# Squares taken further ahead, a second staged norm tile, and a new order of the first loads and weight pairs

**Profiler page.** The page is one execution under the profiler, slowest core; times in us unless marked ns, Lnnn a source line. Parts: engine busy times, 40 slices in busy tenths (PEclk is TensorE's granted clock), DMA queues, the critical chain, the costliest instruction groups (busy, mean ns, idle before and its releaser), DMA issues.

```text
span 3137.3 us, 42789 instructions; the slowest of 8 cores (3112.0 to 3137.3 us)
## 1 busy us (share of the span) xinstructions
PE 2859.5 (91%) x16528; PEld 1356.8 (43%) x16528; DVE 1379.2 (44%) x2764; ACT 1280.5 (41%) x1792; POOL 74.6 (2%) x147
## 2 busy tenths in 40 slices
PE   3599997989999999999968999999999998999998
PEld 1244443434454444544423445444454443444443
DVE  2364314435455445344433645654535543432432
ACT  3311205334444556455244453554655524322211
POOL 1000000000000000000000000000000000000000
PEclk9799999999999999999989999999999999999999
DMA  9677585276935944563874334434335367336446
GB/s 205 123 152 162 117 214 192 92 218 128 171 122 118 162 142 104 119 155 102 253 218 138 95 97 125 117 109 143 93 113 175 128 228 250 121 109 204 150 125 210
DMA packets 142602, 470.76 MB, mean 150 GB/s; under 512 B 17376, under 2 KB 21216, under 8 KB 127712
## 3 DMA queue, kind: packets, MB, share of 16 engines
q1 hardware_dynamic: 126064, 399.80, 40.5%
q0 software_dynamic: 16336, 68.23, 14.8%
HBM read 452.83 MB, written 100.66 MB: 176 GB/s over the span
## 4 chain that ended last, share of the span: by engine, by line
PE 73%; DMA 11%; ACT 8%; DVE 5%; issue 2%; SPq 1%; POOL 0%; ACTq 0%; DVEq 0%; POOLq 0%
PE psall L127 73%; ACT pt L127 4%; DMA mixb<-h 2%; DMA wf<-wgu 1%; DMA xt<-h 1%; DMA h<-hst 1%; DMA accsb<-lamv 1%; DMA accsb<-pos 1%; ACT L127 1%; DMA h<-qk 1%; ACT mu L127 1%; ACT ftf L127 1%; DVE accsb L127 1%; SPq L127 1%; DVE mu L127 0%
## 5 line engine op out<-in xcount | busy, mean ns | idle before, releaser
L127 PE MATMUL psall<-uf,wf 128*128 128x512 bf16 x4224 | 1038.7, 385 | 28.6 <-ACT uf L127 15.8
L127 ACT ACTIVATE pt<-psall 128x1024 bf16<-128x1024 f32 (+3 forms) x520 | 452.7, 872 | 439.0 <-PE psall L127 438.1
L127 PEld LDWEIGHTS psall<-uf,wf 128*128 128x128 bf16 x4224 | 401.3, 99 | 455.8 <-issue 28.5
L127 PE MATMUL psall<-actf,wf 128*128 128x512 bf16 x2112 | 507.9, 380 | 1.2 <-DMA wf<-sdn 1.2
L127 ACT ACTIVATE ftf<-psall 128x512 f32<-128x512 f32 x352 | 210.0, 597 | 692.7 <-PE psall L127 681.8
L127 DVE SCALAR_TENSOR_TENSOR ftf<-ftf,psall 128x512 f32<-128x512 f32 x352 | 241.4, 686 | 490.9 <-ACT ftf L127 481.0
L127 PE MATMUL psall<-mixb,wf 128*128 128x512 bf16 x1408 | 328.4, 389 | 23.7 <-DVE ftf L127 11.4
L127 PE MATMUL psall<-mu,wm 128*128 128x512 bf16 (+2 forms) x1312 | 331.8, 383 | 12.8 <-ACT mu L127 11.3
L127 PEld LDWEIGHTS psall<-actf,wf 128*128 128x128 bf16 x2112 | 199.0, 98 | 207.9 <-issue 8.9
L127 DVE SCALAR_TENSOR_TENSOR hst<-psall,SC,hst 128x512 f32<-128x512 f32 x120 | 90.1, 751 | 439.2 <-PE psall L127 374.4
L127 PE MATMUL psall<-va,pt 128*128 128x129 bf16 x3264 | 268.2, 222 | 1.8 <-ACT pt L127 1.8
(11 more groups left out here) (107 smaller groups left out, 2004.4 us busy)
## 6 DMA issues: line engine op xcount, KB each, us to landing
wf<-sgu SPq DMA_DIRECT2D x242, 512.0 KB, 4.0
wf<-sdn SPq DMA_DIRECT2D x192, 352.0 KB, 4.0
h<-hst SPq DMA_DIRECT2D x120, 256.0 KB, 4.5
xt<-h SPq DMA_DIRECT2D x30, 1024.0 KB, 8.1
wm<-w_ada POOLq DMA_DIRECT2D x32, 512.0 KB, 10.6
hst<-xL SPq DMA_DIRECT2D x64, 256.0 KB, 5.5
mixb<-h SPq DMA_DIRECT2D x16, 1024.0 KB, 7.8
qk<-h SPq DMA_DIRECT2D x16, 1024.0 KB, 6.3
```

The costliest lines, as they stand in the source:

```text
L127: ins = getattr(eng, o.fn[0])(**o.fn[1])
```

**Starting point.**

| | us |
|---|---|
| time, median of 3 | 3141.22 (3134.78 to 3293.72) |
| profiled execution, its own time | 3139.14 |
| its span on the slowest core (core 3) | 3137.3 |
| span, fastest core | 3112.0 |
| TensorE busy | 2859.5 (91%) |
| VectorE busy | 1379.2 (44%) |
| ScalarE busy | 1280.5 (41%) |

**Task.**

```python
mod = (silu(c) @ w_ada + b_ada)            # 9 vectors per sequence
u = modulate(rmsnorm(h, ffn1_norm), sh1, sc1)
h = h + 0.5 * g1 * ((silu(u @ w_gate) * (u @ w_up)) @ w_down)        # 1024 -> 2816 -> 1024
u = modulate(rmsnorm(h, mix_norm), sh2, sc2)
h = h + g2 * hybrid_mixer(u)
u = modulate(rmsnorm(h, ffn2_norm), sh3, sc3)
h = h + 0.5 * g3 * swiglu(u, ffn2_w_gate, ffn2_w_up, ffn2_w_down)
return rmsnorm(h, final_norm)
# hybrid_mixer: u @ w_in splits into q, k, v of 4 differential heads (two softmax maps of 64 each,
# p0 - lam * p1, lam from four vectors of 64) and the latents cq (384), ckv (256), kr (32) of 4 MLA
# heads; latents are RMS-normed and projected up; RoPE; causal attention; norms; concat @ w_out
```

**Patch.**

- Start: the adaLN ring `wm` is switched off after its first four loads, and on again after 45 us of lane credit; tiles 1 and 2 are loaded after the matmuls of adaLN units 3 and 7; the lambda arithmetic is placed 40 instead of 8 credits behind its load.
- FFN groups of more than one tile run the first two weight pairs on each tile in turn, and the other nine pair by pair.
- Squares: `square_stats` keeps two squares ahead of their matmuls instead of one; the mixer's square buffers are four halves of the two `pt` tiles instead of one half of each; `btF` has three buffers; norms called with `split` take every second square, and some scalings, on VectorE.
- Mixer: tiles 0 and 1 are both loaded at the mixer's start, tile 1 into the part of `MU` that holds tiles 2 and 3 later; the lag before the squares is longer. Squares of the latents are issued behind their projections, and the last scaling is moved into the next tile. The first projection sweep yields 1.4 instead of 0.85, and `om_norm` is regrouped.

```diff
+W_PROJ0 = 1.4
...
-        btF = Rot([tile(f"btf{i}", [128, 512], BF16) for i in range(2)])
-        ptp = Rot([tile(f"pt{i}", [128, 1024], BF16) for i in range(2)])
-        sqM = Rot([(t[:, 0:512], tR) for t, tR in ptp.items])
+        btF = Rot([tile(f"btf{i}", [128, 512], BF16) for i in range(3)])
+        ptp = Rot([(sb(f"pt{i}", [128, 1024], BF16), [Res(f"pt{i}a"), Res(f"pt{i}b")]) for i in range(2)])
+        sqM = Rot([(t[:, h * 512:(h + 1) * 512], tR[h]) for h in range(2) for t, tR in ptp.items])
...
+        MUS = [(MU[:].bitcast(F32)[:, k * 1024 + 512:(k + 1) * 1024], muR[k * 4 + 2:k * 4 + 4]) for k in range(NK)]
...
+            o = S.dma("sp", r=[srcR[k] for k in ks] if srcR else [], w=[x for k in ks for x in pcs[k][1]], stream=f"{tag}{h}", out=out, in_=frm)
+            for q in after:
+                S._dep(o, q, "raw")
...
+        def square(ap, res, sqr, eng="act"):
+            sq = sqr.next()
+            if eng == "act":
+                I("act", "activation", r=res, w=[sq[1]], out=sq[0][:], in_=ap, func=AF.Square)
+            else:
+                I("dve", "tensor_tensor", r=res, w=[sq[1]], out=sq[0][:], in0=ap, in1=ap, op=ALU.mult)
+            return sq
...
-        def square_stats(pcs, sqr, bank):
-            prev = None
+        def square_stats(pcs, sqr, bank, split=False):
+
+            live = []
             n = len(pcs)
             for k, (ap, res) in enumerate(pcs):
-                sq = sqr.next()
-                I("act", "activation", r=res, w=[sq[1]], out=sq[0][:], in_=ap, func=AF.Square)
-                if prev is not None:
-                    stat_mm(bank, prev, k - 1, n)
-                prev = sq
+                live.append(square(ap, res, sqr, "dve" if split and k % 2 else "act"))
+                if k > 1:
+                    stat_mm(bank, live.pop(0), k - 2, n)
                 yield
-            stat_mm(bank, prev, n - 1, n)
-            yield
+            while live:
+                stat_mm(bank, live.pop(0), n - len(live) - 1, n)
+                yield
...
-                if src is not None and ("pre", key, h) not in flags:
+                if src is not None and ("pre", key, h) not in flags and not (key[0] == "mu" and key[2] == 0):
                     load_half(pcs, src, srcR, tag, h)
-            for _ in range(lag):
+            if ("pre", key, 0) in flags and ("pre", key, 1) in flags:
+                lag = min(lag, 4)
+            for _ in range(lag + (6 if lag > 4 and dense[0] else 0)):
                 yield 0
...
+            lead = 2 if len(tiles) > 1 else 0
+            for j, ti in [(j, ti) for ti in range(len(tiles)) for j in range(lead)] + [(j, ti) for j in range(lead, 11) for ti in range(len(tiles))]:
+                yield from unit(j, ti)
...
+                pcs, tag = (MUS, "MUS") if tt == 1 else (MIXP, "MIX")
+                nt = {0: 2, 2: 3}.get(tt)
...
+                                      functools.partial(there, tt), lambda: True, ("mu", s, tt), 14, nxt, True))
+            for tt, pcs, tag in ((0, MIXP, "MIX"), (1, MUS, "MUS")):
+                assert there(tt)
+                for h in range(2):
+                    load_half(pcs, hD[0][s, tt], hR[0][s][tt], tag, h)
+            flags.add(("pre", ("mu", s, 1), 0))
+            flags.add(("pre", ("mu", s, 1), 1))
...
-                            yield W_PROJ
+                            yield W_PROJ if a else W_PROJ0
...
-            yield 8.0
+            yield 40.0
...
         def lane_m():
+            yield 45.0
+            wm.on = True
+            wm.pump()
             yield 30.0
...
+        wm.on = False
         for j in range(8):
             if j < 4:
                 ada_unit(j, wm, WM, WMR)
             else:
                 ada_unit(j, wf, WF, WFR)
-            if j == 1:
-                load_tile(QKP, xL[0, 1], None, "QK", [modR])
-            if j == 4:
-                load_tile(MUP, xL[0, 2], None, "MU", [modR])
-                while next(start_norms[1]) is not None:
-                    pass
+            if j == 3:
+                load_tile(QKP, xL[0, 1], None, "QK", [S.ops["pe"][-1]])
+            if j == 7:
+                load_tile(MUP, xL[0, 2], None, "MU", [S.ops["pe"][-1]])
```

**Outcome.** New time over old: 0.9769, so faster.

The kernel after takes 3065.91 us (median of 4 runs, 3060.28 to 3130.63) against 3138.0 us of the kernel before on the same chip: a ratio of 0.9769, 95% interval 0.9748 to 0.979, so about 72 us or 2.3% less. The profiled execution took 3066.18 us. A few executions in which one die ran at a lower clock are left out of all ratios, though not of the medians.

The account below looks back on a forecast made before the run. The prediction took TensorE to bound the kernel, so only its 278 us of idle time and the lower clock's cost could be won. Its terms, 35 + 28 + 7 = 70 us off 3141 us, gave 3071 us, range 3035 to 3115.

Parts of the forecast that it names:

- 7 elsewhere: Latents' and output norms' earlier squares and the third FFN square buffer: perhaps 7 us, with no profile row read for them alone.
- TensorE's idle time, and what the lower clock costs, is all that can be won: Whole kernel: TensorE is busy 2859.5 of 3137.3 us, leaving 278 us idle plus the cost of lower clock after idling.
- The start's 35 us: First 240 us: TensorE waits 41.8 us for squares and 15.8 us for the first scaled tile; 35 of these 57.6 us go.
- The change places the lambda arithmetic much later: Start: VectorE, working in order, stands at the late lambda load while first tiles' norms wait; moving the arithmetic later helps.
- the terms were added: Whole kernel: 35 us in the start, 28 in the mixers and 7 elsewhere make 70 us off 3141 us.
- the change loads tiles 1 and 2 later: Start: tiles 1 and 2 are now loaded later, one reason for taking only 35 of 57.6 us.
- the first FFN weight still land at about 52 us: Start: the first FFN weight lands only at about 52 us, one reason for taking only 35 of 57.6 us.
- The mixers' 28 us: Mixer starts: four 20 us windows hold 36.8 us idle; two tiles loaded ahead, longer lag and four square buffers remove about 28.
- The other side: Attention: larger credits use FFN work earlier, leaving less to fill waits; position loads still stop VectorE; time about 3150 us.

**Why the prediction was right in its time and wrong about the start.**

The forecast was 3071 us, added up from 35 us in the start, 28 in the mixers and 7 elsewhere, and the kernel took 3065.91 us against 3138.0, a ratio of 0.9769 (0.9748 to 0.979).

**The main cause, outright.** The time fell because norms no longer hold up TensorE, in two places. In the mixers, loading the second norm tile into a place of its own, with a longer lag and more FFN work in the first sweep, is worth about 35 us: with all the rest of the change but the start's ordering kept, the kernel took 3068.0 us with that staging and 3103.5 us without. How this divides between the place, the lag and the added FFN work was not tried. In the start, putting the first tiles' squares ahead of the mixer lane's waiting instructions is worth about 20 us: the kernel before took 22 us less (ratio 0.9929) when the mixer lane was merely held back until the three norms had been placed, and 19 us less (0.9939) when only some scalings moved to VectorE, which saved four steps of the generated order and so put the third tile's squares ahead of the mixer lane. The rest was not taken apart by a run: the kernel after without the start's ordering and without the staging still took 31.5 us less than the kernel before by the medians (3103.5 against 3135.0) and 36 by the ratio (0.9884), so some 10 to 15 us beyond the start's 20 belong to the remaining edits, for which the prediction had 7. In the last FFN stage TensorE's 15.9 us of waits for squares are gone; the latents' earlier squares and the regrouped output norm may have a share.

**TensorE's idle time, and what the lower clock costs, is all that can be won.** Right: 56 of the 73 us between the spans are idle time, and the mean granted clock of the slowest core rose from 0.975 to 0.980.

**The start's 35 us.** The size was right for the parts named: the later tile loads, the held adaLN weights, the two weight pairs on tile 0 and the later lambdas together took 34.5 us from the kernel before by the medians (3107.45 against 3141.95) and 39 by the ratio (0.9876). Two steps failed.

The first failed step is "The change places the lambda arithmetic much later". It does not: with 40 instead of 8 credits behind the lambda load, every engine's instructions have the same order, and the kernel took 3140.54 us against 3141.95. Credits count only while the FFN lane has work; in the start it is blocked by norms, and the mixer lane steps on regardless. That VectorE stands at that load is right: 14.2 us in the kernel before, with TensorE's longest wait for a square, 14.7 us, behind it. What this load alone costs was not tried; holding back the whole mixer lane, with its adaLN units and position loads, won 22 us.

The second failed step is that the terms were added: the start's 35 us were booked to the ordering parts alone. In the change they are worth nothing measurable on top of the rest: without all four the kernel took 3068.0 us (ratio 0.9754, 0.9676 to 0.9831), with them 3065.91 (0.9769). The norms' own edits already put the squares ahead of the mixer lane, and both ways remove the same waits: the first FFN stage ends at 468.3 us without the four parts and at 463.6 us with them. With them the FFN begins 20 us earlier (49.0 against 69.0 us) and gives most of it back: the stage is 414.6 instead of 399.3 us long, with 11.7 us of waits for the adaLN weights that were held back and 6.2 us for FFN weights. That the sum came out within 5 us is luck in this respect: the start was counted once, under the wrong heading, and the norm edits' gain in the start was not counted; and the start's 35 us, too many for the 20 that the norm edits win there, make up for mixers and other norms counted too low.

Two smaller readings were off. The prediction said that the change loads tiles 1 and 2 later; they are issued at 27.4 and 46.9 us, against 28.1 and 46.6 before. And it had the first FFN weight still land at about 52 us; the FFN's matmuls on it began at 49.0 us. What it did not see is why the FFN began so late: the bias adds of the adaLN units waited 17.9 and 8.4 us for tile loads that were marked as readers of the result they write. Changing only these loads, and no longer placing tile 1's norm between the adaLN units, started the FFN at 48.1 instead of 66.2 us. It made the kernel slower, 3163.88 us (ratio 1.0064), since the blocked FFN lane then let the mixer lane's waits in front of tile 1: up to 18.6 us for adaLN weights on TensorE, and 28.8 us for the lambda load on VectorE.

**The mixers' 28 us.** Two tiles loaded ahead and a longer lag were to keep TensorE from waiting for the first squares. Right in the wait that goes, and somewhat small in size: about 35 us, the added FFN work included. TensorE's wait for the first square of mixers 0 and 1 was 10.1 and 15.3 us before and is 1.1 and 7.4 us in the kernel after; in the two kernels without the start's ordering it was nil and 6.2 us with the staging, and 9.2 and 11.1 us without. Its waits for the squares and exponentials in `pt` fell from 101.6 to 55.6 us over the run. But it is not won where the prediction read it. The 28 us were taken from 36.8 us of idle time in four windows of 20 us at the mixers' starts. There only 11.5 us went, since waits for weights came in, 9.5 us for a down weight at mixer 1 and 5.4 us for a stored weight at mixer 0, and the mixers' stages became 1.6 and 13.5 us shorter. The rest of the 35 us lies outside these windows, and was not traced to single waits.

**The other side.** Attention did get less to fill its waits, as the prediction feared: the first attention pass grew from 168.0 to 175.1 us, of which TensorE idles 13.0 instead of 7.5 us. In the two kernels without the start's ordering TensorE idled 44.5 us of 741.1 from mixer 0's first attention to the end of its last one with the staging, and 31.6 of 722.9 without. So there the change gives back much of what it wins at mixer 0's start; at mixer 1 no such loss shows.

The Trainium skill, page "DMA: Bandwidth & Descriptors", section "Anatomy of one DMA — SWDGE (gpsimd) path", says that DMA engines do not wait on semaphores and that any such wait happens on the issuing sequencer before dispatch. The section describes loads issued by GpSimd; on SyncE's queue, too, the trace agrees: SyncE's sequencer stood 39.5 us in the kernel before, at the two tile loads that waited for bias adds, then 4.7 us at two weight stores, mostly for the first FFN weight, and the lambda load was issued only behind them, at 52.9 us.

**What to carry to other kernels.**

Where a program generates the order of instructions, compare the emitted order of each engine before costing a move: an edit that looks like a delay may emit the same program, and one that looks like a mere choice of engine may move a wait by a stage. Gains that remove the same wait do not add, so leave each part out of the finished kernel as well as trying it alone. To delay a load, hang it on one instruction, not on a buffer that others still write: as a reader it holds up those writers until it has landed.

**What the runs showed of the hardware that was not expected.**

The 32 KB lambda loads took long to land while the 16 DMA engines were 0.97 busy (0.95 in the kernel after): issued from 52.9 us on, they released VectorE only at 90.6 us in the kernel before, and issued from 48.0 us on at 83.4 us in the kernel after, although they are small beside the 512 KB weight loads in flight. What in the queues holds them so long was not tried.
